# First mixing stage: compression before the scores, compressed scores against block keys, one run of sigmoids, outputs turned inside the branch products

### Which function is being tuned?

```python
(nq, kc, vc, ksl, vsl, kwn, vwn, ng, sq, sk, sv, ga, gb) = split(rmsnorm(h) @ w_in)
kc = rope(gelu(blocks(kc) @ wk1) @ wk2)     # 15 compressed keys for each of 2 key heads
vc = gelu(blocks(vc) @ wv1) @ wv2           # blocks: 32 tokens, every 16
o_cmp = where(vis, softmax(nq . kc), 0) . vc         # 8 query heads of 64, 4 per key head
o_slc = softmax(causal(nq . ksl)) . vsl     # at 256 tokens the top 16 of 4 blocks are all of them
o_win = softmax(banded(nq . kwn)) . vwn
o_a = g0 * o_cmp + g1 * o_slc + g2 * o_win
o_b = banded_softmax_with_sink(sq, sk) . sv          # 8 heads, window 128
merged = sigmoid(ga) * (o_a @ w_branch_a) + sigmoid(gb) * (o_b @ w_branch_b)
h = h + merged @ w_out
```

### What does the change do?

The compression products come ahead of the scores that they stood behind; each gate comes ahead of the scores of its round, and each `cs`, `ct` and the new step `cv` (the product with the compressed values, before a part of `ct`) has a round of its own. The compressed keys are written into the rows and columns of a block matrix, so that one product with all 128 rows serves a head of each key group. The eight sigmoids stand behind the last gate. The transposed outputs go to `on_hi` and `on_lo` instead of `n_hi` and `n_lo`, and the last of the four transposes stands between the first two branch products. The diff, cut to its core:

```diff
@@ -129,13 +129,19 @@
     S = [("gains", 0), ("split", 0), ("root", 0), ("stat", 0), ("gains", 1), ("ffn1", 0), ("split", 1)]
     S += [("proj", 0, "nq0"), ("root", 1), ("proj", 0, "misc"), ("stat", 1), ("proj", 0, "kcvc"), ("proj", 0, "kk"), ("toks", 0),
           ("rope", 0, "nq0"), ("proj", 0, "vv"), ("rope", 0, "sk"), ("proj", 0, "sq0"), ("rope", 0, "k"),
-          ("xpe", "k"), ("proj", 0, "nq1"), ("rope", 0, "sq0"), ("xpe", "v"), ("proj", 0, "sq1"), ("rope", 0, "nq1"), ("rope", 0, "sq1")]
-    fill = [("cmp1", "k"), ("cmp1", "v")] + [("gate", n) for n in range(8)]
-    after = {("cmp1", "v"): [("cmpt", "k")], ("gate", 0): [("cmp2", "k"), ("cmpt", "v")],
-             ("gate", 1): [("cmp2", "v"), ("rope", 0, "kc")], ("gate", 5): [("cs", 0), ("cs", 1)],
-             ("gate", 6): [("ct", 0), ("o", 0, "cmp", 0)], ("gate", 7): [("ct", 1), ("o", 0, "cmp", 1)]}
-    S += attention(0, [("slc", 0), ("slc", 1), ("win", 0), ("win", 1), ("swa", 0), ("swa", 1)], fill, after, 1)
-    S += [("ot", "a", 0), ("ot", "a", 1), ("ot", "b", 0), ("ot", "b", 1), ("branch",)]
+          ("xpe", "k"), ("proj", 0, "nq1"), ("rope", 0, "sq0"), ("xpe", "v"), ("proj", 0, "sq1")]
+    scores, turned, weighted = in_rounds(0, [(a, t) for a in ("slc", "win", "swa") for t in range(NT)])
+    gate = [[("gate", n)] for n in range(8)]
+    S += [("rope", 0, "nq1"), ("cmp1", "k")] + scores[0] + [("rope", 0, "sq1"), ("cmp1", "v")] + scores[1] + turned[0]
+    S += gate[0] + [("cmpt", "k")] + scores[2] + weighted[0] + turned[1]
+    S += gate[1] + [("cmp2", "k"), ("cmpt", "v")] + scores[3] + weighted[1] + turned[2]
+    S += gate[2] + [("cmp2", "v"), ("rope", 0, "kc")] + scores[4] + weighted[2] + turned[3]
+    S += gate[3] + [("cs", 0)] + scores[5] + weighted[3] + turned[4]
+    S += gate[4] + [("cs", 1)] + scores[6] + weighted[4] + turned[5]
+    S += gate[5] + [("ct", 0)] + scores[7] + weighted[5] + [("cv", 0), ("o", 0, "cmp", 0)] + turned[6]
+    S += gate[6] + [("ct", 1)] + scores[8] + weighted[6] + [("cv", 1), ("o", 0, "cmp", 1)] + turned[7] + [("ot", "a", 0)]
+    S += gate[7] + [("sigmoid",)] + weighted[7] + turned[8] + [("ot", "a", 1), ("ot", "b", 0)] + weighted[8]
+    S += [("ot", "b", 1), ("branch",)]
...
+def in_rounds(l, tiles):
 
     turns = [[(a, t, g) for g in r] for a, t in tiles for r in rounds(a, t)]
     last = {(a, t): len(groups(a, t)) - 1 for a, t in tiles}
+
+    def outputs(job):
+        return [("pv", l) + job] + ([("o", l) + job[:2]] if job[2] == last[job[:2]] else [])
+
+    return ([[("s", l) + job for job in jobs] for jobs in turns], [[("t", l) + job for job in jobs] for jobs in turns],
+            [[st for job in jobs for st in outputs(job)] for jobs in turns])
+
+
+def attention(l, tiles, fill, ahead):
+
+    scores, turned, weighted = in_rounds(l, tiles)
     fill = list(fill)
-
-    def scores(n):
-        return [("s", l) + job for job in turns[n]] if n < len(turns) else []
-
-    def weighted(n):
-        out = []
-        for job in turns[n]:
-            out.append(("pv", l) + job)
-            if job[2] == last[job[:2]]:
-                out.append(("o", l) + job[:2])
-        return out
-
-    S = [step for n in range(ahead) for step in scores(n)]
-    for n in range(len(turns)):
-        S += scores(n + ahead)
-        if fill:
-            S.append(fill[0])
-            S += after.get(fill.pop(0), [])
-        turned = [("t", l) + job for job in turns[n]]
-        if ahead == 1:
-            S += (weighted(n - 1) if n else []) + turned
-        else:
-            S += turned + (weighted(n - 1) if n else [])
-    S += weighted(len(turns) - 1)
-    for f in fill:
-        S += [f] + after.get(f, [])
-    return S
+    S = [st for n in range(ahead) for st in scores[n]]
+    for n in range(len(scores)):
+        S += scores[n + ahead] if n + ahead < len(scores) else []
+        S += [fill.pop(0)] if fill else []
+        before = weighted[n - 1] if n else []
+        S += before + turned[n] if ahead == 1 else turned[n] + before
+    return S + weighted[-1] + fill
...
-                    n = st[1]
                     ahead(SL[st])
-                    act.wait_ge(*free_count(st))
-                    nc.scalar.activation(sig_gate[:, 2 * n:2 * n + 2, :], sig_gate[:, 2 * n:2 * n + 2, :], ACT.Sigmoid).then_inc(sig_ready, 1)
+                elif kind == "sigmoid":
+                    for n in range(8):
+                        act.wait_ge(*free_count(("gate", n)))
+                        nc.scalar.activation(sig_gate[:, 2 * n:2 * n + 2, :], sig_gate[:, 2 * n:2 * n + 2, :], ACT.Sigmoid).then_inc(sig_ready, 1)
...
+                    if st == ("ot", "b", 1):
+                        ahead(SL[("wa", 0)])
                     for key, k0, t in split_jobs(st):
                         pb = await_bank(act, key)
-                        nc.scalar.activation((n_hi if kind == "ot" else on_hi)[:, k0:k0 + 4, t * P:t * P + P],
+                        nc.scalar.activation(on_hi[:, k0:k0 + 4, t * P:t * P + P],
...
+                    if st[2] == "kc":
+                        for g in range(2):
+                            c = slice(64 * g, 64 * g + 64)
+                            last = V.tensor_tensor(kcR[c, g, 0:NCMP], view[2][c, g], view[0][c, g], ALU.add)
+                        last.then_inc(rope_done, 1)
+                    else:
+                        V.tensor_tensor(dst, view[2], view[0], ALU.add).then_inc(rope_done, 1)
...
-                    s3 = pb[:, 0:P].rearrange("p (h c) -> p h c", h=8)
+                    s4 = pb[:, 0:P].rearrange("p (j g c) -> p g j c", j=4, g=2)
                     e3 = cmp_e[:, t, :].rearrange("p (h c) -> p h c", h=8)
-                    link(V.tensor_reduce(cneg[:, t, :], s3, AX.X, ALU.max, negate=True))
-                    V.tensor_tensor(e3, s3, bc(cneg[:, t, :], 8, CP), ALU.add).then_inc(cs_ready, 1)
+                    for g in range(2):
+                        last = V.tensor_reduce(cneg[:, t, 4 * g:4 * g + 4], s4[:, g], AX.X, ALU.max, negate=True)
+                    link(last)
+                    for g in range(2):
+                        last = V.tensor_tensor(e3[:, 4 * g:4 * g + 4, :], s4[:, g], bc(cneg[:, t, 4 * g:4 * g + 4], 4, CP), ALU.add)
+                    last.then_inc(cs_ready, 1)
...
-                                    V.tensor_tensor(work[:, 2 * a:2 * a + 2, :], halves(acc[a][:, :]), sig_gate[:, 2 * a:2 * a + 2, :], ALU.mult)
+                                    V.tensor_tensor(work[:, 2 * a:2 * a + 2, :], halves(acc[(a + 2) % 4][:, :]), sig_gate[:, 2 * a:2 * a + 2, :], ALU.mult)
...
-                    for h in range(8):
-                        if h == 4:
-                            settle(mm)
-                        r = slice(64 * (h // 4), 64 * (h // 4) + 64)
-                        mm = MM(pb[:, h * CP:h * CP + CP], nqT[r, h % 4, t * P:t * P + P], kcR[r, h // 4, :], start=False, stop=True,
-                                skip_group_check=True)
+                    for j in range(4):
+                        mm = MM(pb[:, j * 2 * CP:j * 2 * CP + 2 * CP], nqT[:, j, t * P:t * P + P], kcR[:, :, :].rearrange("p g c -> p (g c)"),
+                                start=False, stop=True, skip_group_check=True)
                     mm.then_inc(filled(st), 1)
                 elif kind == "ct":
                     t = st[1]
-                    o = ON[(0, "cmp", t)][0]
                     pe.wait_ge(cp_ready, t + 1)
                     pb = take(pe, st)
                     nc.tensor.transpose(pb[:, 0:P], cmp_p[:, t, :], ident).then_inc(filled(st), 1)
+                elif kind == "cv":
+                    t = st[1]
+                    o = ON[(0, "cmp", t)][0]
                     acc_read(o)
                     pe.wait_ge(*free_count(("cmp2", "v")))
-                    pe.wait_ge(*free_count(st))
+                    pe.wait_ge(*free_count(("ct", t)))
                     MM(acc[o % 2][:, :], cmp_e[:, t, :], vblk, start=True, stop=True).then_inc(cmp_done, 1)
...
-                    for x in "ab":
-                        for t in range(NT):
-                            pe.wait_ge(*free_count(("ot", x, t)))
                     for n in range(2):
                         for x, key in enumerate(("wa", "wb")):
+                            if n == 0:
+                                if x:
+                                    turn_outputs(("ot", "b", 1))
+                                for t in range(NT):
+                                    pe.wait_ge(*free_count(("ot", "ab"[x], t)))
                             s = SL[(key, n)]
                             weights(s)
                             for m in range(4):
                                 b = 2 * n + m // 2
                                 if x and m % 2 == 0:
                                     take(pe, ("wb", b))
-                                bk = acc[b] if x == 0 else bank[JOB[("wb", b)][0]]
```

(81 more changed lines are left out.)

### What did one profiled run look like?

One profiled execution on the slowest core, in us unless ns is written; L12 is line 12 of the kernel. 1 busy time (PEld: TensorE's weight loads), 2 busy tenths in 40 slices (PEclk: granted clock), 3 DMA queues, 4 the chain that ended last, 5 costly groups with the idle time before them and its releaser, 6 DMA issues.

```text
span 1327.8 us, 21675 instructions
## 1 busy us (share of the span) xinstructions
PE 1289.5 (97%) x8902; PEld 1177.9 (89%) x8902; DVE 821.1 (62%) x956; ACT 628.8 (47%) x843; POOL 94.4 (7%) x73
## 2 busy tenths in 40 slices
PE   9999999999989999999999999999999999999997
PEld 7999999789888999999988888999998978899996
DVE  4665556666657555555788756555467986655554
ACT  5444446486424533445644354444464345544443
POOL 0000001100000000002422100000005220000000
PEclk9999999999899999999989899999999989999999
DMA  9565557452226455556514245655643323565551
GB/s 281 184 221 190 185 155 185 127 159 96 96 96 206 159 191 189 190 192 171 170 55 145 64 127 191 191 190 190 183 155 118 117 96 93 164 203 184 184 189 44
DMA packets 173684, 209.94 MB, mean 158 GB/s; under 512 B 24248, under 2 KB 149808, under 8 KB 173488
## 3 DMA queue, kind: packets, MB, share of 16 engines
q1 hardware_dynamic: 173168, 208.52, 49.3%
q10 hardware_dynamic: 448, 0.46, 0.2%
HBM read 207.92 MB, written 1.05 MB: 157 GB/s over the span
## 4 chain that ended last, share of the span: by engine, by line
PE 86%; DVE 5%; ACT 4%; issue 2%; DMA 1%; POOL 1%; SPq 0%; DVEq 0%; POOLq 0%; ACTq 0%
PE bank L1807 70%; PE bank L2258 5%; PE bank L2141 2%; PE bank L1884 2%; DVE w_lo L1314 2%; ACT w_hi L963 2%; PE bank L2055 2%; PE bank L2119 1%; POOL scr L889 1%; PE bank L2127 1%; ACT probs L1251 1%; DMA raw<-in_ffn_up_dram 1%; PE bank L2175 1%; PE bank L1864 1%; DMA raw<-in_ffn_gate_dram 1%
## 5 line engine op out<-in xcount | busy, mean ns | idle before, releaser
L1314 DVE TENSOR_TENSOR w_lo<-raw,w_hi 128x2048 fp32r<-128x2048 f32 (+2 forms) x198 | 444.6, 2247 | 296.2 <-ACT w_hi L963 295.6
L963 ACT ACTIVATE w_hi<-raw 128x2048 fp32r<-128x2048 f32 (+2 forms) x198 | 367.6, 1861 | 239.2 <-PE bank L1807 220.3
L1807 PE MATMUL bank<-n_hi,w_hi 128*128 128x256 f32 x1664 | 477.1, 287 | 3.2 <-DVE n_lo L1771 1.9
L1807 PE MATMUL bank<-n_lo,w_hi 128*128 128x256 f32 x1664 | 473.3, 284 | 0.0
L1807 PE MATMUL bank<-n_hi,w_lo 128*128 128x256 f32 x1664 | 473.1, 284 | 0.0
L1807 PEld LDWEIGHTS bank<-n_hi,w_hi 128*128 128x128 f32 x1664 | 320.1, 192 | 9.4 <-issue 5.6
L1807 PEld LDWEIGHTS bank<-n_lo,w_hi 128*128 128x128 f32 x1664 | 320.2, 192 | 2.3 <-issue 0.5
L1807 PEld LDWEIGHTS bank<-n_hi,w_lo 128*128 128x128 f32 x1664 | 320.0, 192 | 0.0
L1807 PE MATMUL bank<-w_hi,hid_hi 128*128 128x512 f32 (+1 forms) x472 | 181.5, 384 | 1.2 <-DVE hid_lo L1387 1.1
L1807 PE MATMUL bank<-w_lo,hid_hi 128*128 128x512 f32 (+1 forms) x472 | 180.8, 383 | 0.0
L1807 PE MATMUL bank<-w_hi,hid_lo 128*128 128x512 f32 (+1 forms) x472 | 180.2, 382 | 0.0
(11 more groups left out here) (257 smaller groups left out, 1544.6 us busy)
## 6 DMA issues: line engine op xcount, KB each, us to landing
raw<-in_w_ff_dram SPq DMA_DIRECT2D x64, 1024.0 KB, 5.2
raw<-in_w_in_dram SPq DMA_DIRECT2D x31, 1024.0 KB, 5.3
raw<-in_ffn_down_dram SPq DMA_DIRECT2D x22, 1024.0 KB, 4.9
raw<-in_ffn_up_dram SPq DMA_DIRECT2D x21, 1024.0 KB, 5.2
raw<-in_ffn_gate_dram SPq DMA_DIRECT2D x20, 1024.0 KB, 5.2
raw<-in_w_out_dram SPq DMA_DIRECT2D x12, 1024.0 KB, 5.0
raw<-in_w_uq_dram SPq DMA_DIRECT2D x8, 576.0 KB, 4.1
raw<-in_w_in_dram SPq DMA_DIRECT2D x12, 256.0 KB, 3.9
```

The costliest lines, as they stand in the source:

```text
L963: nc.scalar.activation(w_hi[:, s % SPLIT, c0:n], raw[:, s % RING, c0:n], ACT.Copy).then_inc(hi_ready, 1)
L1314: V.tensor_tensor(w_lo[:, s % SPLIT, c0:n], raw[:, s % RING, c0:n], w_hi[:, s % SPLIT, c0:n].bitcast(f32), ALU.subtract).then_inc(lo_ready, 1)
L1807: mm = MM(out, stat(k, a), mov(k, b), start=(first and k == 0 and n == 0), stop=(last and k == K - 1 and n == 2), skip_group_check=True)
```

### How fast was the old version?

| | |
|---|---|
| median of 3 runs | 1330.22 us (1328.27 to 1330.7) |
| profiled execution, its own time | 1329.58 us |
| its span | 1327.8 us |
| TensorE matmul busy (PE) | 1289.5 us, 97% |
| VectorE busy (DVE) | 821.1 us, 62% |
| ScalarE busy (ACT) | 628.8 us, 47% |
| mean granted TensorE clock | 0.983 |
| DMA | 209.94 MB, mean 158 GB/s |

### What was predicted before the run?

The prediction took TensorE to bound the kernel where the change acts. Its terms, 7.4 us of waits + 3.3 compressed scores + 4 clock - 2 new waits, gave 12.7 us less: 1317.5 us, 8 times in 10 between 1310 and 1325 us.

### What happened to the run time?

Run time went down by 1.5%.

The changed kernel takes 1310.08 us (median of 4 runs, 1308.22 to 1311.47) against 1330.46 us of the kernel before in the same comparison: a ratio of 0.9852, 95% interval 0.9837 to 0.9868. It is 20.4 us faster.

A forecast was written before the change was run, and what follows sets the result against it.

The forecast's parts named there:

- waits taken away, less new ones: TensorE's waits in the mixing stage: 7.4 us taken away, against 2 us of new waits.
- compressed scores, their slow clock included: Two groups of compressed scores, 2.18 and 3.30 us, become about 1.1 us each with block keys: 3.3 us less.
- clock elsewhere (estimate): Clock regained in the stage beyond the part counted with the compressed scores: 4 us.
- the clock's 9 us: Loss to a granted clock of 0.95 in the 180 us around the change; half expected back.
- 7.4 of 9.8 us: Of 9.8 us of TensorE waits: 2.4 at the first scores, 4 of 5.3 later, 1 of 2.1 for a bank.
- five waits: TensorE's waits around the change, said to make 9.8 of about 11.5 us idle.
- The new waits of 2 us: Output copies queued behind the eight sigmoids were expected to add 2 us of waits.
- way to a slower kernel: Slab splits and sigmoids stall both stage ends, clock falls again: net loss 4 us, 1334 us; slower by over 0.2% at 0.05.

### Why the prediction had the right direction and half the clock

The kernel went from 1330.5 to 1310.1 us, 20.4 us faster, and 1317.5 us (12.7 us faster) was forecast, so the gain was 1.6 times the forecast one; the measured time lies just inside the lower end of the forecast range, 1310 to 1325. The main cause is that TensorE, which bounds the kernel, is kept busy at full clock through the mixing stage: its waits ahead of the first output product fall by 8 us, the clock's loss in the stage goes from 8.6 us (estimated as length times missing clock) to none, and the compressed scores fill whole rows in half the records. By the profiles, the stage ends 20.5 us earlier and the rest of the kernel differs by 1.0 us.

| term | forecast | measured in the two traces |
|---|---|---|
| waits taken away, less new ones | 5.4 us | 8.2 us (about 10.3 to 2.1) |
| compressed scores, their slow clock included | 3.3 us | 3.4 us (5.48 to 2.06) |
| clock elsewhere (estimate) | 4 us | about 7.5 us (8.6, less the 1.1 counted above) |
| sum | 12.7 us | 19.1 of 20.5 us |

Of the remaining 1.4 us, 0.2 lie ahead of the stage; the others were not traced to a place. The term for the compressed scores came out; the two others were both too small.

**The step that failed: "I expect half of the clock's 9 us back".** In the profiled executions all of it came back; the granted clock of the stage went from 0.95 to 1.00. Over all runs it is a little less: the mean clock of the whole kernel was 0.985 over 18 further runs before (0.982 to 0.990) and 0.990 over 4 after, which is worth about 7 us by the same estimate. The fastest of those 18 had 0.990 too and took 1325.25 us, 15 us more than the new kernel, so the clock is the smaller part of the gain. The error was to treat the clock as a share that shrinks with the waits. Before, it fell in three separate places, and the change took away what stood at each:

- At the first scores TensorE waited 2.4 us for a rotated query, and the clock was 0.90 and 0.78 in the 10 us from there on. With the rotations put back ahead of the compression products the wait returned, the clock was 0.90 and 0.81, and the kernel took 1314.9 us (a new wait of 1.4 us for a weight slab is in that too).
- At the third round's scores it waited 2.1 us for a bank. With only the sigmoids put back behind their gates, the wait returned at 1.6 us with the clock at 0.87 and 0.85 around it, the first output product started 3.3 us later, and the kernel took 1315.8 us (one run of four 1311.7). Each change between exponentials and sigmoids costs ScalarE a table load of 1.28 us, and these stood ahead of the weight slab whose split holds up the copy that frees the bank. That the wait itself makes the clock fall is not shown for this place: with block keys in the old order the same 2.1 us of wait stood at a clock of 1.00.
- In the compressed scores it was busy and the clock still fell to 0.54 and 0.60. With one product per head on 64 rows put back into the new kernel it fell again (0.78 and 0.66) without any new wait, and the kernel took 1316.3 us, 6.2 more: 2.3 from the products and an estimated 3.4 from the clock. On all 128 rows, and without the stop between the row halves, as many narrow products left the clock at 1.00, and the kernel took 1311.1 us. Whether the half-filled rows or the stop did it is open.

The order and the products need each other. Block keys in the old order saved only 4.3 us in the median (1325.2 us), and from nothing to 8 us in single runs. The profiled one was the slowest (1330.1 us): TensorE got earlier to a result of VectorE, waited 2.9 us instead of 1.0, and ran the next 12 us at half clock.

**The waits.** The forecast took 7.4 of 9.8 us, and all but 0.3 us of these went. It speaks of five waits, but the trace has six, two of them of 1.0 us, and the one of 1.5 us stood behind the first of the four output transposes, not ahead of it (it starts at 374.25 us, the next at 376.36 us). For the end of the stage the reason given was that scores, sums or a branch product now stand in between. That is shown for the two waits of 1.0 us for the transposed probabilities: they returned when the products with the compressed values were put back right behind them. It also fits the 1.5 us, as the compressed outputs are now finished at least a round ahead of the transposes. The 1.9 us before the first branch product do not need a branch product in between: with all four output transposes put back ahead of the branch products 0.6 us was left. A part of the change that the forecast did not name is at work there: the first branch product now waits for the copies of its own two transposes, and before it waited for all four. No run undid that alone. The move of the last transposes into the branch products shows no gain in the waits: 1.5 us in the new kernel, 0.6 with all transposes ahead. The old end cost 1.2 us in all (1311.3 us), which the intervals do not separate from nothing, though its profile ends the stage 2.9 us later.

**The new waits of 2 us, blamed on the sigmoids.** The size was near, the cause was another. The eight sigmoids took 4.28 us from 350.19 us on, while TensorE was busy with the last gate and weighted sums; the 1.5 us are for the copies of the last output transposes. The forecast's way to a slower kernel, both ends of the stage stalling for slab splits and sigmoids, did not happen.

The Trainium skill, page "ScalarE: Activation LUTs", section "What ACT_TABLE_LOAD costs", gives about 1283 ns for a table load, and "Table sets: the hidden batching unit" advises to group activations by table set. The traces agree with both: 1.28 us a load, and a stage that is 3.3 us longer when the eight sigmoids are not grouped.

### What carries over to other kernels?

Where one engine bounds the kernel, look at what the clock does behind each wait, and do not price it by a rule. Here 2.4 us of wait took an estimated 1.7 us more from the products that followed, but 3.5 us of idle time within 6 us, at the end of the same stage, took none. Narrow products on half the rows cost more through the clock (an estimated 3.4 us) than by their own length (2.3 us). Read the granted clock in stretches of a few microseconds, find what stands at each fall by itself, and compare the mean clock of several runs, since one profile may show more or fewer falls than the next. Shortening work ahead of a result of another engine is worth little until something stands between: in the old order the shorter products let a wait grow from 1.0 to 2.9 us.

### What did the runs show of the hardware?

The granted clock fell while TensorE was busy throughout. In the new kernel with 64-row products of 16 columns and a stop between the row halves put back, it was 0.66 over a stretch with 6.00 of 6 us busy; with 128 rows, as many records and no stop it stayed at 1.00. The 64-row products did not do it at another place of the same execution (1.00 from 308 to 314 us), so what surrounds them counts.

The lowest granted clock of these stretches was 0.50, half speed: within 12 us at that clock, 16 products of the weighted sum took 3.52 us where 2.00 is usual. The Trainium skill, page "TensorE: Matmul & The Clock Gate", Part 1, states that this gate is binary, with TensorE at 1.2 or at 2.4 GHz; the stretches at 0.50 agree, and values between, such as 0.78, can be read as both levels within one stretch.

Whether the clock falls at a given place varies from execution to execution of the same program. The nine runs with block keys in the old order span 1321.2 to 1330.1 us, and their mean clock goes from 0.991 in the fastest to 0.983 in the slowest. A single profile of such a kernel may show its worst case.

Idle time does not fix it either. The kernel before was idle for 3.5 of 6 us ahead of its first branch product and kept 1.00 behind that; with block keys in the old order it was idle for 3.05 of 6 us at the same place, and the next 6 us had 0.72. At the bank wait of 2.1 us it was the other way round, 0.78 before and 1.00 with block keys.
